# A decoder step on one core: pages, modulation, gates, dilated rows, expert rows and last-norm operands are read at other places

## The diff under test

Seven places are changed. (1) The pages of the first sample are loaded by SyncE, which reads each page number from SBUF into a register, in place of GpSimd's gather; 14 of 16 are issued in the projection phase, in three groups as buffers come free, and two behind the barrier. (2) The store of the modulation (`modd`) is issued by SyncE in the projection phase, before the last two of these pages. (3) The gates are read in three batches of 8 during the projection, into a tile of their own. (4) The pages of the second sample come in two halves. (5) Copying the dilated bias rows (2.3 MB) moves into the projection; three of the 16 sets of dilated cache rows are loaded near the end of the NSA phase into the page buffer, and the others wait until the small operands of the dilated phase have landed. (6) In the expert phase the memsets of `hs` go, unused places of the index list name a real row in place of one that is skipped, and the first gather comes before the other loads. (7) The operands of the last norm, but for `pairs`, are loaded during the experts into buffers free by then.

```diff
 # phase_proj, SyncE, after its loop
+            it = NBLK - 1
+            eng.wait_ge(prod, prod_at(it, 11))
+            eng.wait_ge(summed, summed_at(it - 1, 10))
+            load_even_pages(R, eng, even_pages, 0, 10)
+            eng.wait_ge(prod, prod_at(it, 13))
+            load_even_pages(R, eng, even_pages, 12, 14)
+            eng.wait_ge(mod_done, NPC // KT)
+            for j in range(4):
+                eng.dma_start(R.modd.rearrange(...)[j], mod[32 * j:32 * j + 9, ADA_FIRST:6, :]).then_inc(modd_out, 16)
+            eng.wait_ge(prod, prod_at(it, 15))
+            load_even_pages(R, eng, even_pages, 10, 12)
+            eng.wait_ge(modd_out, 64)
 # phase_proj, GpSimd
-                if it == NBLK - 1:
-                    eng.wait_ge(prod, prod_at(it, 11))
-                    eng.wait_ge(summed, summed_at(it - 1, 10))
-                    gather_even_pages(R, eng, even_pages, 0, PAGES_FIRST)
+                if it == 1:
+                    spread_dil_rows(R, eng)
...
+                if GATES_AT <= it < GATES_AT + 3:
+                    load_gates(8 * (it - GATES_AT))
                 beside(eng, it, 1)
-            eng.wait_ge(mod_done, NPC // KT)
-            for j in range(4):
-                eng.dma_start(R.modd.rearrange(...)[j], mod[32 * j:32 * j + 9, ADA_FIRST:6, :]).then_inc(modd_out, 16)
-            eng.wait_ge(modd_out, 64)
+            eng.wait_ge(R.gates_in, 16 * NH)
 # phase_nsa_sample
+def page_no(R, eng, n, g):
+    return eng.value_load(R.page_of[0:1, 16 * n + g:16 * n + g + 1], min_val=0, max_val=R.i["cache_nsa"].shape[1] - 1)
+def load_even_pages(R, eng, pages, g0, g1):
     for g in range(g0, g1):
-        gather_page(R, eng, pages, g, R.idx_all[:, g:g + 1], R.even_pages)
+        src = R.i["cache_nsa"][0, bass.ds(page_no(R, eng, 0, g), 1)].rearrange("n t a h d -> (n t) (a h d)")
+        eng.dma_start(pages[:, g, :], src).then_inc(R.even_pages[g // 4], 16)
...
-                eng.wait_ge(s["set"], 1)
-                gather_even_pages(R, eng, pages[0], PAGES_FIRST, N_PAGES)
+                load_even_pages(R, eng, pages[0], 14, N_PAGES)          # SyncE, first in the phase
...
+                eng.wait_ge(s["v_ps"], prob_no["seln", DB - 2] + 1)
+                for x, (n, dst) in enumerate(dil_row_slots(even_pages).items()):
+                    load_dil_rows(R, eng, n, dst, R.dil_early[x])       # sets 0, 1 and 3
...
-                for h in range(NH):                                     # ScalarE
-                    act.dma_start(gates[r0:r0 + 4, :, :], R.proj[...]).then_inc(s["gate_in"], 16)
-                act.wait_ge(s["gate_in"], 16 * NH)
                 act.activation(gates, gates, ACT.Sigmoid).then_inc(s["setup_act"], 1)
 # phase_dil_sample
+            eng.wait_ge(s["in"], 96)
+            eng.wait_ge(s["tbl_in"], 16)
             for n in range(2 * DB):
+                if n in DIL_EARLY:
+                    continue
...
-            spread_dil_rows(R, eng)
+            eng.wait_ge(s["T_ps"], 2 * NT)
+            eng.wait_ge(R.tab_out, 48)
             eng.dma_start(rmask[:, :], I["res_mask"]).then_inc(R.dil_tab_in, 16)
-            eng.wait_ge(R.tab_out, 48)
 # phase_router
-            dve.tensor_tensor(W["own"][:, 0, :], own[:, :], own2[:, :], ALU.add).then_inc(s["out"], 1)
+            dve.scalar_tensor_tensor(W["own"][:, 0, :], own[:, :], 2.0 * TOK - 1.0, own2[:, :], ALU.min, ALU.add).then_inc(s["out"], 1)
 # phase_experts, SyncE
             eng.wait_ge(R.mods_out, 16)
+            eng.wait_ge(s["hs_in0"], 16)
...
+                if j == 8:
+                    load_last_small(R, W, eng)
+            eng.wait_ge(R.ring_used, gu_done(NE - 2))
+            eng.wait_ge(s["hsT_ps"], 4 * (NE - 2) + 4)
+            load_last(R, W, eng)
+            eng.wait_ge(s["dn"], 4 * (NE - 2) + 4)
+            load_last_vectors(R, W, eng)
             eng.wait_ge(R.ring_used, gu_done(NE - 1))
-            load_last(R, W, eng, s["dn"])
             eng.wait_ge(s["y_out0"], 16 * (NE // 2))
             eng.wait_ge(s["y_out1"], 16 * (NE // 2))
 # phase_experts, GpSimd
-            for i in range(2):
-                eng.memset(hs[i][:, :], 0.0).then_inc(s["hs_zero"], 1)
-            eng.wait_ge(s["hs_zero"], 2)
             gather(0)
+            foreign(0)
             gather(1)
-            foreign(0)
```

More of the change, by code:

```diff
@@ L36 @@
 NBKT = 32
+DIL_EARLY = (0, 1, 3)
 C_Q = 0
@@ L176, in __init__ @@
         self.gate_in = self.sem("gate_in")
+        self.gates_in = self.sem("gates_in")
         self.dil_tab_in = self.sem("dil_tab_in")
+        self.dil_early = [self.sem(f"dil_early{n}") for n in DIL_EARLY]
         self.last_in = self.sem("last_in")
@@ L464, in phase_proj @@
     HB = BLK // 2
+    GATES_AT = C_GATE // BLK + 3
     mod, ct = M["mod"], M["ct"]
@@ L701, in all_stored, with load_gates @@
                 eng.sem_inc(stage_free, 1)
+            def load_gates(h0):
+                for h in range(h0, h0 + 8):
+                    r0 = 32 * (h // G) + 4 * (h % G)
+                    eng.dma_start(R.gates[r0:r0 + 4, :].rearrange("p (b c) -> p b c", c=3),
+                                  R.proj[SEQ:TOK, C_GATE + 3 * h:C_GATE + 3 * h + 3].rearrange("(b q) c -> q b c", q=DS)).then_inc(R.gates_in, 16)
             eng.sem_inc(stage_free, 1)
+            eng.memset(R.gates[:, :], 0.0).then_inc(gates_set, 1)
+            eng.wait_ge(gates_set, 1)
             c0 = (NBLK - 1) * BLK
@@ L1624, in phase_nsa_sample @@
         knt = small[:, 0:128].rearrange("p (k a t) -> p k a t", k=2, a=2)
-        gates = small[:, 128:152].rearrange("p (b c) -> p b c", c=3)
+        gates = R.gates[:, :].rearrange("p (b c) -> p b c", c=3)
         overlap, forced = small[:, 152:185], small[:, 185:251]
@@ L1632, in phase_nsa_sample @@
         sq = e[0:NS, 0:1536]
-        s = {n: R.sem("ns_" + n, ctx) for n in ("in", "gate_in", "set", "ps", "setup", "setup_act", "o_out",
-             "win_in0", "win_in1", "second_in", "cmp_in0", "cmp_in1", "sel_in0", "sel_in1", "comp", "kc_ready", "kt_ps", "kt_ready", "s_ps", "s_read",
+        s = {n: R.sem("ns_" + n, ctx) for n in ("in", "ps", "setup", "setup_act", "o_out",
+             "win_in0", "win_in1", "cmp_one", "cmp_in0", "cmp_in1", "sel_in0", "sel_in1", "comp", "kc_ready", "kt_ps", "kt_ready", "s_ps", "s_read",
              "new_ps", "new_read", "imp_read", "gsum_ps", "gsum_read", "nm_c", "nm_w", "nm_s", "exp_c", "exp_w", "exp_s", "pcn",
@@ L1707, in _ @@
                 load_win(0)
[L1708 to L1711, removed]
+                for half in range(2):
+                    for g in range(N_PAGES):
+                        src = I["cache_nsa"][0, bass.ds(page_no(R, eng, 1, g), 1), :, 2 * half:2 * half + 2].rearrange("n t a h d -> (n t) (a h d)")
+                        eng.dma_start(pages[1][:, g, 512 * half:512 * half + 512], src).then_inc(s["sel_in1" if half else "cmp_one"], 16)
+                    if half == 0:
+                        load_win(1)
                 for m in range(2, DB):
@@ L2147, in dil_tabs, with dil_row_slots, load_dil_rows, phase_dil_sample @@
     return tabs[:, 0:NG * DH * W_DIL].rearrange("p (n c) -> p n c", c=W_DIL), tabs[:, NG * DH * W_DIL:NG * DH * W_DIL + P]
-def phase_dil_sample(R, tabs):
+def dil_row_slots(even_pages):
+    flat = even_pages[:, :, :].rearrange("p g c -> p (g c)")
+    return {n: flat[:, 4608 * x:4608 * x + 4608].rearrange("p (t c) -> p t c", t=9) for x, n in enumerate(DIL_EARLY)}
+def load_dil_rows(R, eng, n, dst, sem):
+    kv, b = n // DB, n % DB
+    for g, (win, dil) in enumerate(DIL):
+        src = R.i[f"cache_dil{g}"][0, b, :, kv].rearrange("r h d -> r (h d)").rearrange("(m j) c -> m j c", j=dil)
+        t0, w = (0, 1) if g == 0 else (1 + 4 * (g - 1), 4)
+        eng.dma_start(dst[:, t0:t0 + w, :], src[:, 0:w, :]).then_inc(sem, 16)
+def phase_dil_sample(R, tabs, even_pages):
     nc, I = R.nc, R.i
@@ L2165, in phase_dil_sample @@
         oh = xt[0:33, 4608:4608 + NG * DS * 160].rearrange("p (g q c) -> p g q c", g=NG, q=DS)
-        rows = [R.ring[:, :, :, :].rearrange("p a b c -> p (a b c)")[:, 4608 * n:4608 * n + 4608].rearrange("p (t c) -> p t c", t=9) for n in range(3)]
-        rows += [R.sb(f"rows{n}", [P, 9, 512], ctx=ctx)[:, :, :] for n in range(3, NSLOT)]
+        tab, rmask = dil_tabs(tabs)
         ring = R.ring[:, :, :, :].rearrange("p a b c -> p (a b c)")
-        tab, rmask = dil_tabs(tabs)
+        rows = dil_row_slots(even_pages)
+        rows.update({n: ring[:, 4608 * x:4608 * x + 4608].rearrange("p (t c) -> p t c", t=9) for n, x in ((2, 2), (4, 0), (5, 1))})
+        rows[6] = R.sb("rows6", [P, 9, 512], ctx=ctx)[:, :, :]
+        spare = even_pages[:, :, :].rearrange("p g c -> p (g c)")[:, 3 * 4608:]
         kT = [ring[:, 13824 + 512 * a:14336 + 512 * a] for a in range(2)]
         z0 = [xt[:, 8448 + P * a:8448 + P * a + P].rearrange("p (h t) -> p h t", h=DH) for a in range(2)]
[L2172 to L2176, removed]
+        z_first = spare[:, 0:1024]
```

(46 more changed lines are left out.)

47 lines of the change are left out of this document (19 added, 28 removed).

## What the kernel has to compute

```python
mod = silu(c) @ w_ada + b_ada                       # sh1, sc1, g1, sh2, sc2, g2
h = x * (1 + sc1) + sh1
proj = h @ w_in                                     # queries, keys, values, gates
# sample rows: compressed + selected + window attention over 16 pages of 128 rows, found by page_table,
#              mixed by sigmoid(gate); and dilated attention over cache_dil0..2 in 3 groups of 4 heads
# prompt rows: the same two kinds of attention over the new rows
x = layer_norm(ALPHA * x + (1 + g1) * (mix @ w_o), ln_g[0], ln_b[0])
h = x * (1 + sc2) + sh2
f = moe(h)                                          # 16 experts of width 256, 2 for each row
x = layer_norm(ALPHA * x + (1 + g2) * f, ln_g[1], ln_b[1])
```

## The kernel as it stood

| | before |
|---|---|
| median of three runs | 2678.88 us |
| the profiled execution, its own time | 2685.54 us |
| its span | 2683.7 us |
| TensorE busy | 2289.4 us (85%) |
| VectorE busy | 795.4 us (30%) |
| ScalarE, GpSimd busy | 492.2 us, 463.3 us |
| granted TensorE clock, mean | 0.913 |
| moved by DMA | 649.33 MB, mean 242 GB/s |

### One profiled run, no edit

One profiled execution on the slowest core, in us unless ns is written; L12 is line 12 of the kernel. 1 busy time (PEld: TensorE's weight loads), 2 busy tenths in 40 slices (PEclk: granted clock), 3 DMA queues, 4 the chain that ended last, 5 costly groups with the idle time before them and its releaser, 6 DMA issues. The chain is left out here.

```text
span 2683.7 us, 43402 instructions
## 1 busy us (share of the span) xinstructions
PE 2289.4 (85%) x17824; PEld 1512.0 (56%) x17824; DVE 795.4 (30%) x2000; ACT 492.2 (18%) x1234; POOL 463.3 (17%) x680
## 2 busy tenths in 40 slices
PE   7699999999999993888698759998999678999930
PEld 2287788888888882666454635554444434444410
DVE  1122221112221110333232567772241611111108
ACT  1000000000000000344321546561000101111111
POOL 1010111100111003642110125551000021221200
PEclk9679999999999996899788879999999679999975
DMA  9947778777777847796497544446564367888663
GB/s 352 345 158 254 283 273 292 285 290 256 254 288 269 306 149 269 272 327 233 139 361 265 151 139 153 142 175 246 181 230 149 126 281 274 308 316 312 243 217 116
DMA packets 190090, 649.33 MB, mean 242 GB/s; under 512 B 34437, under 2 KB 52709, under 8 KB 162176
## 3 DMA queue, kind: packets, MB, share of 16 engines
q1 hardware_dynamic: 150424, 461.39, 48.6%
q0 software_dynamic: 35584, 175.21, 17.9%
q10 hardware_dynamic: 3888, 9.97, 1.0%
HBM read 705.94 MB, written 158.49 MB: 322 GB/s over the span
## 5 line engine op out<-in xcount | busy, mean ns | idle before, releaser
L3256 PE MATMUL bank<-weights,hsT 128*64 128x512 f32 x512 | 230.0, 603 | 14.4 <-DMA weights<-in_w_gate_up,gidx 13.6
L2499 PE MATMUL bank<-weights 128*128 128x512 f32 x512 | 229.5, 609 | 7.1 <-DMA weights<-in_w_o 7.1
L3257 PE MATMUL bank<-weights,hsT 128*64 x512 | 230.0, 603 | 0.0
L548 PE MATMUL bank<-even_pages,weights 128*128 128x256 f32 x960 | 215.2, 382 | 0.0
L548 PE MATMUL bank<-weights 128*128 128x256 f32 x960 | 214.3, 381 | 0.5 <-ACT proj_stage L613 0.5
L548 PE MATMUL bank<-even_pages 128*128 128x256 f32 x960 | 211.5, 381 | 0.0
L548 PEld LDWEIGHTS bank<-even_pages,weights 128*128 128x128 f32 x960 | 179.9, 190 | 48.4 <-issue 12.6
L548 PEld LDWEIGHTS bank<-weights 128*128 128x128 f32 x960 | 181.6, 190 | 37.2 <-issue 13.1
L548 PEld LDWEIGHTS bank<-even_pages 128*128 128x128 f32 x960 | 181.1, 190 | 36.9 <-issue 13.0
L2499 PEld LDWEIGHTS bank<-weights 128*128 128x128 f32 x512 | 99.3, 196 | 130.2 <-issue 130.2
L3256 PEld LDWEIGHTS bank<-weights,hsT 128*64 128x64 f32 x512 | 69.5, 139 | 132.8 <-issue 124.1
(11 more groups left out here) (524 smaller groups left out, 3262.7 us busy)
## 6 DMA issues: line engine op xcount, KB each, us to landing
weights<-in_w_gate_up SPq DMA_DIRECT2D x32, 2048.0 KB, 9.7
weights<-in_w_in SPq DMA_DIRECT2D x60, 1024.0 KB, 14.5
out<-in_cache_dil POOLq DMA_DIRECT2D x28, 2044.0 KB, 11.6
weights<-in_w_ada SPq DMA_DIRECT2D x43, 1024.0 KB, 9.4
weights<-in_w_ada SPq DMA_DIRECT2D x16, 2048.0 KB, 18.2
weights<-in_w_o SPq DMA_DIRECT2D x16, 2048.0 KB, 9.6
wd<-in_w_down SPq DMA_DIRECT2D x16, 2048.0 KB, 9.4
proj_stage<-in_w_ada SPq DMA_DIRECT2D x21, 1024.0 KB, 8.1
```

Source lines behind the costliest of these rows:

```text
L548: last = pe.matmul(bank[q][i][:, 0:HB], a[:, k, q, :], b[:, k, :], start=(start and k == 0), stop=(k == 7), skip_group_check=True)
L2499: mm = pe.matmul(u_bank[u % 5][:, :], R.xt[:, k, t * P:(t + 1) * P], R.ring[:, sl + k // 8, k % 8, :], start=(k == 0), stop=(k == KT - 1))
L3256: pe.matmul(gu_bank[HALF:P, :], hsT[j % 2][:, k, HALF:P], R.ring[:, 2 * (j % 2) + half, k % 8, :], start=(k == 0), stop=(k == KT - 1))
L3257: last = pe.matmul(gu_bank[0:HALF, :], hsT[j % 2][:, k, 0:HALF], either(R.weights, slot, GU, k * BLK), start=(k == 0), stop=(k == KT - 1))
```

## A guess before measuring

TensorE works nearly without a gap within phases; the change acts on its idle time at four seams. 27 + 13 + 8 + 16 = 64 us, some 3 us taken back: 2617 us, 2600 to 2642 in 8 cases of 10.

## Timing with the edit

The kernel now needs 1.8% less time.

The median of eight runs is 2632.4 us (2628.17 to 2640.09), against 2681.18 us (2674.34 to 2686.61) of eight runs of the kernel before: a ratio of 0.9824 with a 95% interval of 0.9805 to 0.9842, so faster by 1.8%. The profiled execution took 2636.77 us, its span is 2634.9 us. TensorE is busy for 2285.1 us, 4 us less than before: what went is idle time, not work. The mean granted clock is 0.923 where it was 0.913.

What follows compares the result with a forecast made beforehand.

Steps and rivals of the forecast that it cites:

- the seam behind the projection with the sample attention: Between projection and sample attention: 23 us less wait for pages, 4 us more as ScalarE no longer waits for gates; 27 us.
- the dilated phase: Dilated phase: holding rows back cuts the 17.3 us operand wait to about 9 us, early sets remove 5.7 us; 13 us.
- the experts with the wait for their first rows: First expert's row wait 8 us shorter; some 3 us taken back for longer gathers and operands sharing DMA engines.
- the last norm: At the end: the reload of the pairs waits only for the scatter, about 7 us; the chain starts 16 us earlier.
- The wait for the first expert rows: First expert: without memsets and competing weights, the wait for gathered rows falls from 17.3 to about 9 us; 8 us.
- Its second reason: Dilated phase: the later 5.7 us wait for rows goes, with three sets of rows loaded early.
- the first one: Seam behind the projection: store some 7 us earlier, two pages left; wait 41.5 to 18 us, plus 4 us from gates.
- The way to a slower kernel that the prediction named: Experts: reads of one row for unused places slow 16 gathers, about 5 us each, 80 us; some 2695 us; slower 0.02.

## Afterwards

### Why the prediction was right, and which of its steps missed

The prediction was 2617 us, with a range of 2600 to 2642 us; 2632.4 us was measured, 49 us less than before where some 62 us were forecast. By place, forecast against measured: the seam behind the projection with the sample attention 27 against 12.7 us, the dilated phase 13 against 14.6 us, the experts with the wait for their first rows 5 against 0.3 us, the last norm 16 against 21.7 us. That the range held owes something to luck, as the last norm gave back part of what the other places fell short of.

The main cause of the measured outcome is that TensorE's idle time at four places became shorter by 55 us, and the dilated phase by another 8 us, while two phases took 14 us more; no work was saved (TensorE busy for 2285.1 us, 2289.4 us before). The largest place is the last norm. SyncE had issued 24 operand loads ahead of the reload of the results, from 1.4 us before the last scatter on; with them loaded during the experts, the reload follows the scatter by 3.3 us in place of 22.4 us, and the stage behind TensorE's last expert matmul is 85.9 us in place of 107.5 us. With these loads alone put back it was 108.1 us, and the kernel took 2655.4 us, 0.9886 of the kernel before on the same chip where the whole change has 0.9824. That was forecast as 16 us and measured 21.7 us: the reload was taken to follow the scatter by about 7 us, and the first tile now also begins 9.8 us behind the reload in place of 12.3 us.

The wait for the first expert rows was forecast to fall by 8 us and fell by 8.4 us, from 17.3 to 8.9 us; with the expert part alone undone it was 17.3 us again.

The dilated phase was forecast to give 13 us (the terms, 17.3 less 9 and 5.7 us, make 14) and gave 14.6 us with the gap ahead of it. Its second reason was wrong: the three sets of rows loaded early are worth some 1 us (128.7 us without them, 127.4 to 128.3 us with them), and the 5.7 us wait for rows was already down to 0.9 us without them.

The step that failed most is the first one, that at the seam behind the projection 23 us less of wait and 4 us more from the gates would stay. The wait fell by 18.6 us, from 41.5 to 22.9 us, and the mechanism was not the one forecast. The prediction let the barrier wait for the modulation store, whose slowest piece was to take 12.2 us, and let it open earlier as the store is issued 7 us earlier. The 12.2 us belong to a later load; the store's four pieces landed after 3.1 to 4.1 us. The last engine at the barrier is GpSimd. When its own stores have landed it stands in an instruction named DRAIN, for 7.0 us before the change and 7.8 us after it, and the barrier opens 1.2 and 0.9 us behind its end. Since SyncE issues the modulation store now, the DRAIN begins 7.5 us behind the last projection matmul in place of 12.5 us, and the barrier opens 16.3 us behind that matmul in place of 20.7 us. This is 4.4 of the 18.6 us. The other 14.2 us come from the pages: with two left to load behind the barrier and not six, TensorE begins 6.6 us behind it in place of 20.9 us. That the estimate came as near as it did is luck as far as the barrier goes.

Two runs show that it is not the store. Issued by ScalarE another 6.9 us earlier against the last projection matmul, it was done 5.7 us earlier, and the barrier hardly moved (0.5 us). With half the data of the first sample's pages left out of the loads the barrier moved by 2.9 us, as GpSimd's last projection rows landed after 3.5 us in place of 6.4 us; before the change they took 4.9 us. In the eight kernels with the change or a variant of it the barrier opened 9.1 to 9.2 us behind the landing of these rows, whatever the store did. What the DRAIN waits for no run shows. The Trainium skill states in Trainium Kernel Development and Optimization, section Key Constraints, that transfers issued by SyncE, ScalarE and GpSimd run on the same 16 DMA engines, and that issuing from several engines saves only issue time. The runs agree: GpSimd's rows landed 2.9 us sooner beside half the page data on SyncE's queue, and the store on ScalarE's queue, issued 6.9 us earlier, was done 5.7 us earlier. The Trainium skill's DMA: Bandwidth & Descriptors, section Anatomy of one DMA, puts the fixed part of a transfer that GpSimd issues at about 2.0 us; the 72 KB pieces of the store took 3.1 to 4.1 us on GpSimd's queue before the change.

Then the sample attention gave 5.9 us back, where 4 us were forecast to come on top. The 5.3 us wait for ScalarE, which was held by the gates, did go, though 3.1 us for VectorE stand in its place. The largest single part is that TensorE now begins the phase 17.7 us earlier and the loads for the second sample begin only 1.5 us earlier (1045.18 us, not 1046.63 us), so that it catches up with them and waits 5.7 us. With those pages loaded whole the wait was 15.2 us and the stage 271.1 us. The clock does not explain it: in the 33 us from 1057 us on 0.64 is granted, where it was 0.78 in the 32 us from 1078 us before, but over the whole stage it is 0.93 against 0.92, and TensorE is busy for 219.1 us in it, 222.0 us before. How much the stage gave back is known less well than the table says, as it took 261.4 to 268.6 us in the other kernels that left it alone, with that wait at 1.5 to 4.0 us.

The expert phase took 8.1 us more, where 3 us had been taken back for longer gathers and for the operands' share of the DMA engines. Two causes are measured. The 17 small loads issued ahead of the tenth expert's weights delay these: the tenth expert takes 31.7 us, and 25.8 us with them moved to the end, where they cost nothing (last norm 85.9 us both times). And with the old gathers and index list the stage is 410.4 us in place of 416.3 us; as it took 412.8 to 417.6 us in four other kernels that left the phase alone, this share is 2 to 7 us. The first expert gave 2.4 us of this back by itself, at 28.9 us in place of 31.3 us.

The way to a slower kernel that the prediction named, 5 us more at each of 16 experts, did not come: seven of the 16 still take 24.1 us, and the 7.9 MB more (657.22 MB against 649.33 MB) cost, with the new order, 5.9 us in all by the two profiles.

### What to carry to other kernels

A load that is moved ahead of a barrier pays only down to the next thing that the barrier waits for, and it can itself push that thing back: find the engine that comes last, by the sequencer's rows at the barrier's own line, and what its last transfer shares the DMA engines with. Here taking a store off GpSimd paid, and issuing the same store still earlier did not. Before a landing time is used, look at which transfers the view holds: a tile's view over a long window mixes a store with later loads of the same name, and here that gave 12.2 us for a store of 4 us. When an engine starts a phase earlier, its second need comes earlier too; if the loads for that still start behind the barrier, part of the gain is given back as a new wait. Many small loads belong where the issuing queue has nothing urgent behind them: here 17 of them made one expert 5.9 us longer, and cost nothing at the end of the last one.

### What the runs showed of the hardware

GpSimd's DRAIN at the barrier behind the projection took 7.8 us in all eight kernels with the change or a variant of it and 7.0 us before, whether the DMA engines were busy when it began or not; at the barrier ahead of the last norm it took 6.6 us in both kernels. At both it begins when GpSimd's own last transfer has landed. The 8 us without traffic ahead of the barrier before the change are this DRAIN, 1033.1 to 1040.1 us, and the barrier's last microsecond:

```profile
1033.00:1041.00 8.00, 0.00 (x0) 0.00 (x0) 0.00 (x0) 0.00 (x0) 0.00 (x0) 0.50 0.00 0
```

What it waits for is not settled. At the last norm it is now next in line: after the change the barrier there opens 0.9 us behind the DRAIN's end (2560.6 us), and the first pair has landed 0.4 us before, so an even earlier reload would not start the first tile sooner.

A store of 256 KB of projection rows on GpSimd's queue landed after 3.5 us beside half the page data, 4.9 us before the change and 5.7 to 6.4 us beside whole pages. The last scatter of an expert's results landed after 3.2 us alone, and after 9.6 and 9.9 us with 24 operand loads issued around it.
